# A decoder layer step: rows of the second and third expert pair by gathered row numbers instead of products

**Profile.** The page is one execution under the profiler, slowest core; times in us unless marked ns, Lnnn a source line. Parts: engine busy times, 40 slices in busy tenths (PEclk is TensorE's granted clock), DMA queues, the critical chain, the costliest instruction groups (busy, mean ns, idle before and its releaser), DMA issues.

```text
span 884.6 us, 13219 instructions
## 1 busy us (share of the span) xinstructions
PE 804.5 (91%) x5121; PEld 573.2 (65%) x5121; DVE 429.4 (49%) x1074; ACT 312.7 (35%) x783; POOL 155.6 (18%) x153
## 2 busy tenths in 40 slices
PE   5999899999989897999999999989899988788885
PEld 5999889999978796678888544786233323223342
DVE  4564487777675769787246425370011111111217
ACT  6883445444363248876431201200011101001015
POOL 0001435353013371100000000013211111211000
PEclk9999999999988799999999999999999999999998
DMA  9322111121062123774722492566999999999374
GB/s 329 94 83 75 58 49 49 49 56 42 2 249 78 53 94 109 234 258 156 287 96 96 159 424 86 197 280 256 422 368 427 422 424 425 419 425 421 143 258 191
DMA packets 35999, 184.42 MB, mean 208 GB/s; under 512 B 12028, under 2 KB 12684, under 8 KB 25377
## 3 DMA queue, kind: packets, MB, share of 16 engines
q1 hardware_dynamic: 27008, 161.44, 46.9%
q0 software_dynamic: 7744, 17.86, 5.9%
q10 hardware_dynamic: 1184, 4.26, 1.2%
HBM read 171.23 MB, written 20.77 MB: 217 GB/s over the span
## 4 chain that ended last, share of the span: by engine, by line
PE 65%; DMA 16%; DVE 8%; ACT 5%; issue 2%; SPq 2%; POOL 1%; POOLq 0%; ACTq 0%; DVEq 0%
PE bank L647 10%; PE bank L648 9%; PE bank L649 9%; PE bank L1124 8%; PE bank L640 7%; DMA x_f<-in_w_gu 5%; DMA y_f<-in_w_gu 5%; PE bank L1133 4%; PE bank L741 2%; PE bank L835 2%; DMA o_sssm<-y_f 2%; PE bank L867 1%; PE bank L775 1%; SPq L527 1%; PE bank L714 1%
## 5 line engine op out<-in xcount | busy, mean ns | idle before, releaser
L647 PE MATMUL bank<-r_r,w_r 128*128 128x268 f32 x416 | 124.8, 300 | 10.9 <-DVE w_r L1645 10.3
L648 PE MATMUL bank<-y_r,w_r 128*128 128x268 f32 x416 | 119.6, 287 | 0.0
L649 PE MATMUL bank<-r_r,w_r 128*128 128x268 f32 x416 | 119.5, 287 | 0.0
L1124 PE MATMUL bank<-x_f,r_f 128*64 128x512 f32 x224 | 89.5, 626 | 10.6 <-DMA y_f<-in_w_gu 6.1
L647 PEld LDWEIGHTS bank<-r_r,w_r 128*128 128x128 f32 x416 | 79.2, 190 | 13.0 <-DVE w_r L1645 10.3
L648 PEld LDWEIGHTS bank<-y_r,w_r 128*128 128x128 f32 x416 | 79.2, 190 | 1.7 <-issue 1.7
L649 PEld LDWEIGHTS bank<-r_r,w_r 128*128 128x128 f32 x416 | 79.0, 190 | 0.0
L648 PE MATMUL bank<-w_r,r_r 128*128 128x512 f32 x192 | 75.6, 394 | 0.0
L1124 PE MATMUL bank<-y_f,r_f 128*64 128x512 f32 x160 | 73.7, 615 | 1.6 <-DVE r_f L2171 0.9
L2174 DVE TENSOR_TENSOR y_f<-bank,y_f 128x256 f32<-128x256 f32 x17 | 7.2, 424 | 132.4 <-ACT y_f L1573 124.7
L647 PE MATMUL bank<-x_r,r_r 128*128 128x512 f32 x160 | 64.2, 401 | 3.7 <-DVE w_r L1961 2.1
(11 more groups left out here) (422 smaller groups left out, 1716.8 us busy)
## 6 DMA issues: line engine op xcount, KB each, us to landing
x_f<-in_w_gu SPq DMA_DIRECT2D x14, 2048.0 KB, 28.3
y_f<-in_w_gu SPq DMA_DIRECT2D x10, 2048.0 KB, 30.8
w_f<-in_w_d SPq DMA_DIRECT2D x19, 1024.0 KB, 27.3
w_f<-in_w_f SPq DMA_DIRECT2D x26, 512.0 KB, 3.6
w_f<-in_w_t SPq DMA_DIRECT2D x5, 2048.0 KB, 8.6
w_f<-in_w_gu SPq DMA_DIRECT2D x5, 2048.0 KB, 24.7
x_f<-in_w_d SPq DMA_DIRECT2D x10, 1024.0 KB, 31.7
r_f<-in_w_gu SPq DMA_DIRECT2D x4, 2048.0 KB, 28.9
```

Source lines behind the costliest of these rows:

```text
L647: pe.matmul(out, ah, bh, start=start, stop=False)
L648: pe.matmul(out, ah, bl, start=False, stop=False)
L649: return pe.matmul(out, al, bh, start=False, stop=stop)
L1124: ins = pe.matmul(out[half, :], XT[:, k, half], wgu[s][:, k, :], start=(k == 0), stop=(k == KC - 1))
```

**Timings so far.**

| what | value |
|---|---|
| time, median of 3 runs | 885.94 us (883.3 to 888.77) |
| profiled execution, its own time | 886.33 us |
| its span, granted clock | 884.6 us, 0.969 |
| TensorE busy, share of the span | 804.5 us, 91% |
| VectorE / ScalarE / GpSimd busy | 429.4 / 312.7 / 155.6 us |
| DMA, moved and mean | 184.42 MB, 208 GB/s |
| chain of waits: DMA of gate and up weights into `x_f` and `y_f` | 5% and 5% of the span |
| chain of waits: gather of rows into `r_f`, issue to landing | 8.60 us from 619.05 us |
| chain of waits: ten scatters to `scr_id` | from 591.92 us, each about 1 us and 0.3 us to the next |
| timeline, VectorE: ten operations that make `hot` (128x256) | 583.50 to 587.51 us, 0.35 and 0.48 us each |

**Computes.**

```python
def hier_moe(h, rg_w, rg_b, re_w, re_b, w_gate, w_up, w_down):
    x = h.reshape(-1, D_MODEL)
    g_logits = x @ rg_w + rg_b
    g_sel = jnp.argmax(g_logits, axis=-1)          # 1 of 4 groups
    ...
    e_in = jnp.take_along_axis(e_logits, g_sel[:, None, None], axis=1)[:, 0]
    top_v, top_i = lax.top_k(e_in, 2)              # 2 of its 8 experts
    ...
    for g in range(N_EXPERT_GROUPS):
        hid = silu(einsum('md,edf->mef', x, w_gate[sl])) * einsum('md,edf->mef', x, w_up[sl])
        y = y + einsum('mef,me,efd->md', hid, wg, w_down[sl])
```

**Modification.** TensorE picks rows for the first pair only (N_HOT = 1). For the next two pairs (N_EARLY = 2) VectorE makes 0/1 matrices in bf16 (`early`), and TensorE multiplies them with two columns (`place`: the row's number in its tile, and the tile's first number) to get the row numbers of the two pairs; VectorE adds the two and doubles them. GpSimd gathers both pairs' rows with these numbers after the third of its ten scatters. The seventh slot's gate and up load stands ahead of the loop of loads and waits for the first pick and the stores of `h1`. The fourth pair's gather is the first that uses `rows_at`.

```diff
-N_HOT = 2
+N_HOT = 1
+N_EARLY = 2
...
-        hot = [*(cut(R1 + 2 * D + N_HOT * P * t, N_HOT * P) for t in range(NT - 1)), cut(RX + 16384, N_HOT * P)]
-        iota_hot = cut(RX + 16384 + N_HOT * P, N_HOT * P)
+        hot = [cut(R1 + 2 * D + N_HOT * P * t, N_HOT * P) for t in range(NT)]
+        iota_hot = cut(RX + 16640, (N_HOT + N_EARLY) * P)
+        early = [cut(R1 + N_EARLY * P // 2 * t, N_EARLY * P // 2).bitcast(BF16) for t in range(NT)]
+        place = cut(RX + 17034, NT).bitcast(BF16).rearrange("p (t c) -> p t c", c=2)
+        early_n = cut(RX + 17100, N_EARLY)
+        early_at = cut(RX + 17102, N_EARLY).bitcast(I32)
...
+            sp.wait_ge(S["xtr_mm"], N_HOT)
+            sp.wait_ge(S["h1_out"], 16 * 2 * NT)
+            load_gate_up(sp, 6)
...
-                if b == 1:
-                    sp.wait_ge(S["xtr_mm"], N_HOT)
-                    sp.wait_ge(S["h1_out"], 16 * 2 * NT)
-                    load_gate_up(sp, 6)
...
+            def early_rows():
+                pe.wait_ge(S["hot_dv"], 2 * NT)
+                for u in range(N_EARLY):
+                    ins = group(pe, pb[5][:, 2 * u:2 * u + 2],
+                                [(early[t][0:tile_rows(t), P * u:P * (u + 1)], place[0:tile_rows(t), t, :])
+                                 for t in range(NT)])
+                ins.then_inc(S["rk_mm"], 1)
+
             pe.wait_ge(S["mt_ev"], 2 * NT)
             turn_main_x(0)
+            early_rows()
...
+            v.tensor_copy(place[:, :, 0], pk("iota_p").broadcast_to((P, NT)))
+            for t in range(NT):
+                v.memset(place[:, t, 1:2], float(row_cols(t)[0]))
+            for u in range(N_HOT + N_EARLY):
                 ins = v.tensor_scalar(iota_hot[:, P * u:P * (u + 1)], pb[5][:, 0:P], float(P * u - 1), None, ALU.add)
             link(ins)
...
-                link(v.tensor_scalar(hot[t], iota_hot, near[:, t:t + 1], None, ALU.is_equal))
-                v.scalar_tensor_tensor(hot[t], iota_hot, near[:, NT + t:NT + t + 1], hot[t],
+                link(v.tensor_scalar(hot[t], iota_hot[:, 0:N_HOT * P], near[:, t:t + 1], None, ALU.is_equal))
+                v.scalar_tensor_tensor(hot[t], iota_hot[:, 0:N_HOT * P], near[:, NT + t:NT + t + 1], hot[t],
+                                       ALU.is_equal, ALU.add).then_inc(S["hot_dv"], 1)
+            for t in range(NT):
+                link(v.tensor_scalar(early[t], iota_hot[:, N_HOT * P:], near[:, t:t + 1], None, ALU.is_equal))
+                v.scalar_tensor_tensor(early[t], iota_hot[:, N_HOT * P:], near[:, NT + t:NT + t + 1], early[t],
                                        ALU.is_equal, ALU.add).then_inc(S["hot_dv"], 1)
             link(v.tensor_reduce(extra, over[:, :, :], AX, ALU.add))
...
+            v.wait_ge(S["rk_mm"], 3)
+            dve_link[0](v.tensor_reduce(early_n, pb[5][:, 0:2 * N_EARLY].rearrange("p (u c) -> p u c", c=2), AX, ALU.add))
+            v.tensor_scalar(early_at, early_n, 2.0, None, ALU.mult).then_inc(S["hot_dv"], 1)
...
+        def pool_gather(p, x, at, done, bound=2 * NTOKENS - 1):
+
+            p.indirect_dma_start(x, None, scr_h, bass.IndirectOffsetOnAxis(ap=at.bitcast(U32), axis=0),
+                                 bounds_check=bound, oob_is_err=False).then_inc(S[done], 16)
+
+        def pool_early(p):
+
+            p.wait_ge(S["none_pl"], 2)
+            p.wait_ge(S["hot_dv"], 2 * NT + 1)
+            p.wait_ge(S["h1_out"], 16 * 2 * NT)
+            for u in range(N_EARLY):
+                b = N_HOT + u
+                pool_gather(p, X[x_buffer(b)], early_at[:, u:u + 1], f"xs_in{x_buffer(b)}")
...
+                    if k == 0 and t == 3:
+                        pool_early(p)
...
-            for b in (N_HOT, N_HOT + 1):
-                gather_pair(b, f"xs_in{x_buffer(b)}")
             for b in range(FIRST):
-                if b:
+                if b == 0:
+                    p.wait_ge(S["xtr_mm"], N_HOT + 1)
+                    gather_pair(N_HOT + N_EARLY, f"xs_in{x_buffer(N_HOT + N_EARLY)}")
+                else:
                     p.wait_ge(S["xtr_mm"], min(b + 2, FIRST))
```

More of the change, by code:

```diff
@@ L289, in build @@
         far, base = more(2 * NT), more(2 * NT)
-        near = cut(RX + 16384 + 2 * N_HOT * P, 2 * NT)
+        near = cut(RX + 17024, 2 * NT)
         thr8 = more(EPG)
@@ L2127, in dve_route @@
             v.wait_ge(S["rk_mm"], 1)
-            for u in range(N_HOT):
+            v.tensor_copy(place[:, :, 0], pk("iota_p").broadcast_to((P, NT)))
+            for t in range(NT):
+                v.memset(place[:, t, 1:2], float(row_cols(t)[0]))
+            for u in range(N_HOT + N_EARLY):
                 ins = v.tensor_scalar(iota_hot[:, P * u:P * (u + 1)], pb[5][:, 0:P], float(P * u - 1), None, ALU.add)
@@ L2419, in gather @@
             def gather(x, at, done, bound=last):
-                p.indirect_dma_start(x, None, scr_h, bass.IndirectOffsetOnAxis(ap=at.bitcast(U32), axis=0),
-                                     bounds_check=bound, oob_is_err=False).then_inc(S[done], 16)
+                pool_gather(p, x, at, done, bound)
             def scatter(at, y, done, bound=last):
```

**Predicted.** The DMA engines' weight stream was taken to set the end, not TensorE's work. Sum: 5 - 0.8 - 1.2 - 2 plus about 1.5 hidden, some 2.5 us gained, giving 883.5 us, range 879.5 to 888.

**After the run.** Change in run time: -0.43%.

| | before | after |
|---|---|---|
| median of 18 runs each | 887.81 us (883.0 to 893.43) | 883.62 us (879.17 to 890.66) |
| ratio, 95% interval | | 0.9957 (0.9936 to 0.9977) |
| profiled execution, span | 886.33, 884.6 us | 885.38, 883.7 us |
| DMA, moved | 184.42 MB | 185.12 MB |

The kernel became 0.43% faster: 0.0043 x 887.81 = 3.8 us, between 2.0 and 5.7 us. The two profiled spans differ by 0.9 us only, so what follows compares stretches of the traces and not their ends.

What follows compares the result with a forecast made beforehand.

Steps and rivals of the forecast that it cites:

- What bounds the stretch: From 592 to 608 us, routing chain gives way to DMA engines; the seventh slot's 2 MB load in idle time returns 5 us.
- Delay of the next loads: Loads issued at 603.73 us before come about 0.8 us later, from some 0.9 us more VectorE work ahead of the first pick.
- A gap of 2 us behind the early load: Some 2 us of stream lost while TensorE turns round, expert 6's weights no longer standing between those of experts 7 to 10.
- The extra gather: One more gather of 0.5 MB costs 1.2 us of stream, part of it in the idle time.
- 8.6 us for the early ones: Gathers of the second and third pair, issued near 599 to 601 us, take 8.6 us and land near 609 us.
- The fourth pair would barely feel the later row numbers: The remaining row numbers come about 6 us later, which the fourth pair should barely feel.

**Why the prediction held, and where its steps missed.**

The prediction was 883.5 us in 879.5 to 888, a gain of some 2.5 us from the weight stream. Measured were 883.62 us against 887.81 us, 3.8 us (2.0 to 5.7) less.

That 883.5 and 883.62 lie 0.1 us apart is luck: the forecast was worked out from 885.94 us, the median of three runs, the kernel before came out at 887.81 us, and single runs of one kernel spread over 10 us. What can be judged is the gain and its terms.

**Main cause.** The change let 2 MB of expert weights (the seventh slot's, whose place the tokens' rows `h1` had held) load about 16 us earlier, issued at 596.43 us instead of 612.71 us, in a stretch in which the DMA engines had been idle, and the weight stream that begins there sets the end of the kernel. With only this load put back to its old place in the program the changed kernel took 890.38 us, 1.0021 times the kernel before (0.9985 to 1.0057): the whole gain was gone, though TensorE no longer made the second pick (9.4 us of products that gathered the second pair's rows). By the middles of the two ratios (0.9957 and 1.0021) the place of the load is worth 5.7 us in the changed kernel, and the rest of the change costs 1.9 us, each uncertain by 3 to 4 us. With 9.1 us of idle products added to TensorE in the changed kernel it took 884.13 us: its own work does not set the end there.

**What bounds the stretch: right.** The prediction said that idle DMA time before the stream is what can be won, 5 us by the load. The DMA share of 592 to 600 us rose from 0.01 to 0.34 and of 600 to 608 us from 0.40 to 0.77, 5.6 us less idle time. That is not the load's 5 us alone: the load and two early gathers (2.1 and 1.0 MB) came in, and 0.9 MB of the next loads, which had begun there before, went out. Later both traces are at 1.01 and 422 GB/s (700 to 780 us). The Trainium skill ("DMA: Bandwidth & Descriptors", "Where 436 GB/s comes from") gives 435 GB/s as the ceiling of the path into SBUF; the trace agrees, its stream lies 3% below that over these 80 us.

**Delay of the next loads, 0.8 us: missed, the term that was sized worst.** They came 3.85 us later (607.58 us instead of 603.73 us). Of this, 0.95 us was there when the first pick started (585.38 us instead of 584.43 us), 0.84 us of it from before any changed instruction. Another 1.2 us is VectorE: the prediction counted the new operations ahead of the first pick, which moved `near` by 0.3 us only (4.8 instead of 4.5 us after the operation that makes `chosen`), and had no term for the ten operations behind it that make `early` (587.58 to 591.58 us, 4.0 us). They lengthen the routing chain whose end VectorE waits for before it copies the first pair's rows; the chain ended at 597.53 us, behind the pick's end at 596.40 us (before, at 593.47 us, ahead of the pick's end at 595.45 us), and the first `gate_up` waited 1.45 us on that. The last 1.7 us is TensorE's clock in the first `gate_up`: the granted clock was 0.55 in 598.4 to 601.6 us (before, 1.00 in all of 592 to 608 us), and six of its products took 1.06 us, the level of 1.2 GHz, instead of 0.59 us, that of 2.4 GHz.

**A gap of 2 us behind the early load: not at its place.** The prediction put it between the loads of experts 7 and 8 and those of 9 and 10. There the stream ran on: 1.01 in 612 to 616 us, 1.00 in 616 to 640 us. The hole stood ahead of these loads: the early load had landed at about 604.6 us and the early gathers by 607.5 us, the next load was issued at 607.58 us, and in 606 to 612 us the engines moved 101 GB/s at a share of 0.56 (before, 402 GB/s at 0.95). So it is the cost of the delay above, and not a term beside it. Where the second pick was kept on TensorE, with the early load alone, a gap stood at the place foreseen: 0.67 in 617 to 621 us.

**The extra gather, 1.2 us of stream: about right.** 0.7 MB more moved, 1.7 us at 422 GB/s, part of it in idle time. The Trainium skill says that transfers started by any engine run on the same 16 DMA engines and interleave ("DMA: Bandwidth & Descriptors", "Issuing engines are not separate DMA queues"). The trace agrees: the two early gathers, issued by GpSimd beside SyncE's early load, landed 5.7 and 6.1 us after their issue at 600.01 and 601.37 us, the fourth pair's, in the full stream, took 10.86 us. The prediction had 8.6 us for the early ones.

**The fourth pair would barely feel the later row numbers: missed, without a cost that shows.** The first gather that uses them was issued 6.3 us later (the fourth pair's at 625.35 us; before, the third pair's at 619.05 us), as forecast, but TensorE waited 4.21 us for that pair's rows, as long as it had waited for the third pair's before (3.75 us): the wait moved on by one pair. The stream kept a share of 1.00 from 616 to 640 us and 1.03 from 640 to 652 us through it.

**Not foreseen.** Before, the stream ran short once more, 0.91 in 640 to 652 us; after, it did not: TensorE ended the third pair's `gate_up` 9.3 us sooner (632.04 instead of 641.38 us), and expert 11's load was asked for at 637.50 us instead of 644.18 us. That is 1.1 us. So the gain came out near the forecast in part because errors offset each other: the delay was 3 us longer than forecast, while the gap of 2 us did not come beside it and these 1.1 us were won.

**Still open.** The early load alone, with the second pick kept on TensorE, took 885.12 us, 0.9976 times the time before (0.9943 to 1.0008). So of the 3.8 us that load gives some 2 us by itself; whether the removed pick adds the rest, by asking for the next loads sooner, or the two runs differ by their uncertainty only, these runs do not tell. One trace each points to the former, weakly: 62 us behind the first pick's end, and less the extra bytes moved, the DMA engines were ahead of the kernel before by 1.2 MB in the changed kernel and by 0.9 MB with the load alone, an estimate of 2.9 and 2.1 us at 422 GB/s.

**What to carry to other kernels.**

Where a stream of loads sets the end, look for the time in which the DMA engines have nothing to do before it, and for the load that could be issued there but waits for a buffer; work taken off another engine counts when it frees that buffer or asks for the next load sooner. An operation added behind the one on the path is not free when a later step waits for the whole chain. Compare the traces of two kernels from a common event, not from the start of the span.

**What the runs showed of the hardware.**

TensorE's clock fell after a short pause with little work: in the changed kernel it had the ten products with two columns (0.65 us) and a wait of 1.45 us behind the first pick, the granted clock was 0.55 in 598.4 to 601.6 us, and six of the first `gate_up` products took 1.06 us; in the kernel before, with 0.83 us of pause at that place, all took 0.59 to 0.64 us. The other three profiles fit: with the load put back and with 9.1 us of products added, both with the two-column products and a wait of 1.46 and 3.1 us, some took 1.06 us; with the early load alone, 0.83 us of pause, none did. The same first pick took 11.02 us in three profiles, where the granted clock fell to about 0.5 during it, and 9.39 us in the two in which it did not.

The start of the first pick lay at 584.43 us in the kernel before and at 587.72 us in the run with the early load alone, with the same instructions ahead of it: 3.3 us from one execution to the next, nearly the size of the gain.
